# Delta rule: VectorE's addition of the head sums moved from behind a round's convolution to ahead of it

## The diff under test

`head_sums_add(m - 3)` is called at the start of VectorE's round m, ahead of the modulation and the convolution, where it was called behind them. The function and everything on the other engines stay as they are.

```diff
             for m in range(28):
+                if 3 <= m < 19:
+                    head_sums_add(m - 3)
                 if 2 <= m < N_LATE + 2:
                     modulation(*LATE[m - 2])
                 if m < QKV:
@@
                         else:
                             ins.then_inc(conv_done, up(conv_done, f"conv{m}"))
                             dve.wait_ge(conv_done, now(conv_done))
-                if 3 <= m < 19:
-                    head_sums_add(m - 3)
                 if m == 19:
                     dve.wait_ge(act_drained, at("k_root"))
```

## The program it belongs to

```python
def gdn_mixer(h, conv_buf, s0, w_in, conv_w, a_log, dt_bias, o_norm, w_out):
    proj = h @ w_in
    qkv, z, b_raw, a_raw = jnp.split(proj, [i1, i2, i3], axis=-1)
    qkv, conv_new = causal_short_conv(qkv, conv_buf, conv_w)
    q, k, v = jnp.split(qkv, [GDN_QK_DIM, 2 * GDN_QK_DIM], axis=-1)
    q = l2norm(q.reshape(B, L, GDN_HEADS, GDN_DK)) * (GDN_DK ** -0.5)
    k = l2norm(k.reshape(B, L, GDN_HEADS, GDN_DK))
    ...
    o, s_new = gated_delta_rule(q, k, v, g, beta, s0)
    o = rmsnorm(o, o_norm) * jax.nn.silu(z.reshape(B, L, GDN_HEADS, GDN_DV).astype(F32))
    ...
```

## Baseline

| what | value |
|---|---|
| time, median of 3 runs | 1613.9 us |
| lowest and highest | 1613.22 and 1622.78 us |
| the profiled execution's own time | 1618.17 us |
| span of its profile | 1616.5 us |
| PE (TensorE matmul) busy | 1330.6 us, 82% |
| DVE (VectorE) busy | 578.4 us, 36% |
| ACT (ScalarE) busy | 301.8 us, 19% |
| bytes moved by DMA | 305.50 MB, mean 189 GB/s |

### Its profile

How to read it: one execution, slowest core, us unless ns; L and a number is a source line. 1 busy time by engine, 2 the same in 40 slices (tenths; PEclk the granted TensorE clock), 3 DMA queues, 4 the chain that set the end, 5 groups by cost and what they waited for, 6 DMA issues and landing times. The chain is left out here.

```text
span 1616.5 us, 22710 instructions
## 1 busy us (share of the span) xinstructions
PE 1330.6 (82%) x9346; PEld 1080.2 (67%) x9346; DVE 578.4 (36%) x1121; ACT 301.8 (19%) x406; POOL 142.2 (9%) x268
## 2 busy tenths in 40 slices
PE   5976677778999988983899984998999839999864
PEld 4755455556777887762778764778777627787754
DVE  3622322224867144354011116986411240111106
ACT  3411111102431112013111104320100231111103
POOL 0001100001100000003800002010000020000011
PEclk8988888889999897996899996996899968999986
DMA  8533443435811224135799957269722136999734
GB/s 351 231 131 133 164 172 135 160 149 202 366 56 41 42 68 144 52 117 210 252 408 344 360 193 273 54 116 181 230 86 79 53 118 246 357 351 357 295 122 162
DMA packets 113492, 305.50 MB, mean 189 GB/s; under 512 B 40513, under 2 KB 66881, under 8 KB 89601
## 3 DMA queue, kind: packets, MB, share of 16 engines
q1 hardware_dynamic: 107728, 282.31, 49.7%
q0 software_dynamic: 5680, 22.02, 3.8%
HBM read 241.07 MB, written 63.23 MB: 188 GB/s over the span
## 5 line engine op out<-in xcount | busy, mean ns | idle before, releaser
L837 PE MATMUL acc<-hT,ring 128*128 128x288 f32 x1280 | 322.4, 412 | 7.7 <-DVE hT L1812 7.7
L837 PEld LDWEIGHTS acc<-hT,ring 128*128 128x128 f32 x1280 | 243.7, 192 | 81.6 <-issue 16.5
L1142 PEld LDWEIGHTS acc<-zT,ring 128*128 128x128 f32 x2176 | 253.9, 196 | 20.3 <-issue 14.4
L1142 PE MATMUL acc<-zT,ring 128*128 128x128 f32 x2176 | 254.8, 279 | 4.6 <-ACT zT L1492 2.3
L1150 PE MATMUL acc<-ring,zT 128*128 128x512 f32 x272 | 124.9, 602 | 8.6 <-DVE zT L2291 2.9
L2291 DVE TENSOR_TENSOR zT<-zT,acc 128x256 f32<-128x256 f32 x32 | 13.5, 421 | 249.8 <-ACT zT L1497 249.8
L837 PE MATMUL acc<-yT,ring 128*128 128x288 f32 x384 | 93.3, 406 | 0.0
L1150 PEld LDWEIGHTS acc<-ring,zT 128*128 128x128 f32 x272 | 48.9, 189 | 64.3 <-issue 62.1
L2022 DVE TENSOR_SCALAR big<-yT,extra 128x512 f32<-128x512 f32 x24 | 11.9, 497 | 209.4 <-ACT yT L1607 209.3
L837 PEld LDWEIGHTS acc<-yT,ring 128*128 128x128 f32 x384 | 73.0, 190 | 20.2
L2296 DVE COPY yT<-acc 128x1024 f32<-128x1024 f32 x32 | 39.2, 1225 | 124.8 <-PE acc L1150 124.8
(11 more groups left out here) (420 smaller groups left out, 1600.2 us busy)
## 6 DMA issues: line engine op xcount, KB each, us to landing
ring<-in_w SPq DMA_DIRECT2D x102, 1024.0 KB, 8.2
ring<-in_w_mod_mix SPq DMA_DIRECT2D x24, 1024.0 KB, 9.9
ring<-in_w_mod_ffn SPq DMA_DIRECT2D x24, 1024.0 KB, 6.9
yT<-xs SPq DMA_DIRECT2D x34, 512.0 KB, 8.7
ring<-in_w_in SPq DMA_DIRECT2D x16, 1024.0 KB, 7.0
ys<-yT SPq DMA_DIRECT2D x32, 512.0 KB, 8.1
xs<-S SPq DMA_DIRECT2D x3, 4096.0 KB, 33.7
ring<-in_glu SPq DMA_DIRECT2D x8, 1024.0 KB, 7.3
```

Of the source, the lines that this page charges most:

```text
L837: mm = pe.matmul(ps[:, b, 0:HT], w[:, k, :], rhs[:, k, HT * b:HT * b + HT], start=(k == 0), stop=(k == KD - 1))
L1142: mm = pe.matmul(acc[:, H_ACC, x, P * f:P * (f + 1)], wv[:, f, k, :], xt[:, k, :], start=(k == 0), stop=(k == KD - 1), skip_group_check=True)
```

## A guess before measuring

The prediction took TensorE's waits, not its work, to bound rounds 3 to 18: 90 us of waits plus 32 us of clock give 122 us, or 1492 us; possible late weights made it 1496 us, range 1484 to 1526.

## Measured

New time over old: 0.9218, so faster.

The kernel after takes 1490.82 us (median; 1484.82 to 1493.51), the kernel before 1614.92 us on the same chip. The ratio is 0.9218, 95% interval 0.9175 to 0.926: 124 us less.

The account below looks back on a forecast made before the run.

Parts of the forecast that it names:

- All 16 waits go: Rounds 3 to 18 of the projection loop: TensorE's waits for the head sums' buffer should all vanish, 90.3 us.
- The clock behind the waits: Matmuls just behind a wait ran at granted clock 0.50; without waits, 2 us less in each of 16 rounds, 32 us.
- its 2 us for a round: Head sums to next projection: 5.04 us behind a wait, 2.7 estimated without; other rounds nearer 4.1, so 2 us counted.
- A give-back of 4 us through late weights: Two rounds' five 1 MB units need about 19 us at 271 GB/s, of about 21; late loads move 1492 to 1496 us.
- The way to a slower kernel: TensorE waits as long at another buffer read behind the convolution, and the addition delays each convolution: about 1623 us, chance 0.01.
- the prediction's sum: Waits of 90 us plus clock gain of 32 us in rounds 3 to 18: 122 us, or 1492 us.
- The upper end of its range: 1526 us: the clock stays low in these rounds and only the 90 us of waits are gained.
- The lower end: 1484 us for the whole kernel, the fastest time in the forecast range, stated without a working.

## Looking back

### Why the prediction was right

**The main cause.** The addition was the only reader of the head sums' accumulator buffer, and it stood on VectorE behind a convolution that could begin only when TensorE had ended the round's projection. TensorE needs that buffer for the very next matmul, so it stood through ScalarE's copy, the eight taps and the addition in 16 rounds (in the last of them the turn of the modulation values, which takes the last sums' buffer, stood in the same way). Called ahead of the convolution, the addition frees the buffer about 5 us before TensorE asks for it (166.45 and 171.44 us in one round). Between two landmarks around these rounds, the head sums of round 2 and the turn in round 20, TensorE's idle time fell from 90.35 us to none, and its busy time for the same matmuls from 225.09 to 190.84 us: 124.6 us together, against 124.1 us in the medians.

**All 16 waits go (90.3 us): right.** That the buffer's release is what counts, and not VectorE's order as such, was shown from the other side: with the addition left behind the convolution and a second buffer for the sums, the kernel took 1495.85 us, 15 of the 16 waits were gone, and the last, 5.79 us, stood where the buffer was still shared. With the addition moved only to between ScalarE's copy and the first tap, the waits were 23.7 us and the time 1509.79 us. The Trainium skill's page "PSUM — Partial Sum Buffer" (Summary: rules for kernel authors) advises to evacuate PSUM promptly because it is small. This trace agrees with the advice, with 90.35 us for a buffer that was read one convolution too late, but not through the reason given: there was room for a second buffer.

**The clock behind the waits (32 us estimated): right, about 33 us measured.** Behind a wait of 5.5 to 5.8 us the matmuls up to the next projection ran at a granted clock of 0.50 to 0.62, where 0.50 is the lower of its two levels, 1.2 GHz. Everything between the landmarks after the change ran at 1.00, which is 2.4 GHz. That it is the idle time which costs the clock was shown by filling it: with 22 unused matmuls in each wait the rounds of the kernel before became 33.1 us shorter and the clock 1.00, while VectorE was as late as ever. The Trainium skill's page "TensorE: Matmul & The Clock Gate" (What's actually happening) says that the throttled state is the default and activity releases it; the trace agrees, with 0.84 over these rounds before and 1.00 after. The prediction took its 2 us for a round from two rounds and from the matmuls ahead of the projection alone. Over all 16 rounds these lost 30.6 us against the same rounds after. It left out that six of the 16 projections behind them were slowed as well, to 0.93 to 0.97 and by 2.5 us together. The remaining 1 us of the 34.25 us is not clock: it also came with 16 short waits at a clock of 1.00 (191.91 against 190.84 us).

**A give-back of 4 us through late weights: this was the term that was mis-sized.** No such loss came: TensorE waited for no transfer in these rounds. The prediction read 271 GB/s, the mean of one 5.08 us stretch, as the rate at which weights can come. In that stretch the DMA engines were busy for only 0.65 of the time; 271 / 0.65, an estimate, is 417 GB/s. After the change the transfers reached 424 GB/s in a stretch of 7.96 us, at a busy share of 1.01, so the 5 MB of two rounds (5.24 million bytes) need about 12 us of the 21 us that two rounds last. The Trainium skill's page "Perfetto Trace Analysis" (Engine Utilization, under Roofline) puts the ceiling of the 16 DMA engines together, when one core alone is active, at about 435 GB/s, and the 424 GB/s agree with that.

**The way to a slower kernel: it did not come.** The prediction feared that TensorE would stand as long at another buffer read behind the convolution. There is none in these rounds; TensorE was busy for all of the 190.84 us between the landmarks. It also feared that the addition would delay each convolution. It does not, since VectorE still waits for ScalarE's copy ahead of all 18 convolutions of the stretch, 101.1 us in all, and for nothing else.

**The numbers of the forecast.** Without the give-back the prediction's sum was 1492 us, 1 us from the measured 1490.82 us. That it came so close is partly luck, since the four executions spread from 1484.82 to 1493.51 us. The upper end of its range, 1526 us, is called the time with the waits gone and the clock still low; that sum comes out only from the profile's span (1616.5 - 90.3), and from the time of 1613.9 us it is 1523.6 us. The lower end, 1484 us, is given without a working.

### What to carry to other kernels

When an engine waits for a buffer, look at what its reader does ahead of the read: work that itself needs the waiting engine's newest result puts that engine's whole round trip into the wait. Reading what is ready before starting what must still be waited for cost nothing here, and it did at least as much as a second buffer for the same sums (1490.82 us against 1495.85 us). It has to stand ahead of the wait and not only ahead of the work: called behind the wait for ScalarE's copy, the same addition still cost 19 us (1509.79 us). Count with the wait also what the clock loses behind it: here 33 us on top of 90 us. The prediction came within 2 us of that from the trace before alone, by setting rounds with a wait beside one without.

### What the runs showed of the hardware

Waits of 1.3 to 1.6 us in 16 rounds, 23.7 us together, cost no clock: the granted clock stayed at 1.00 and TensorE's busy time between the landmarks was 191.91 us, against 190.84 us without waits. Waits of 5.5 to 5.8 us in the same places cost about 2 us each on top of themselves; the one such wait left in the kernel with two buffers cost 7.75 us for its 5.79. The lengths between were not tried. And more work made the kernel faster: 352 matmuls whose results nobody reads took 33.1 us off the rounds, because they kept the clock up for those that follow.
